# An attention step split into six parts that are hooked at different quarters of the input projection

## What was changed

The attention step `att:i` becomes six hooks at quarters of their own. In the kernel before, call i did the scores of step i, the division and the transposes of step i - 1 and the product with the values of step i - 2, three quarters apart. The rotary tables are made right after the first misc step (quarter 13, before 36), in another place of memory, with four more small ones for the sample rows. The sample rows of aq and ak are scaled by ScalarE out of PSUM and rotated at full width by three VectorE operations. The rounds begin at the same place, 14 of them two quarters apart and 18 one and a half apart; the merge stands at quarter 117, before at 121. The sample part of `idx_back` becomes a hook of its own.

```diff
-        at(21, "idx_score:1")
-        at(22, "gates")
-        at(23, "idx_score:2", "idx_sel:1")
+        at(20, "idx_score:1")
+        at(21, "idx_score:2", "idx_sel:1")
+        at(22, "idx_back_s")
+        at(23, "gates")
         at(31, "idx_score:3", "idx_sel:2")
-        at(36, "tables")
...
-        for g, quarter in (("aq", 55), ("ak", 70), ("av", 82), ("mq", 88), ("mk", 101)):
+        for g, quarter in (("aq", 70), ("ak", 82), ("av", 85), ("mq", 88), ("mk", 101)):
             at(quarter, f"samp:{g}")
-        for g, quarter in (("aq", 85), ("ak", 92)):
+        for g, quarter in (("aq", 72), ("ak", 84)):
             at(quarter, f"head_s:{g}")
             at(quarter + 6, f"back_s:{g}")
-        for i in range(H * NTT + 2):
-            at(57 + 3 * i, f"att:{i}")
-        for i in range(TOPK_S // 8):
-            at(56 + 2 * i, "rounds:1")
-        at(114, "ml_prep")
+        for i in range(H * NTT):
+            quarter = 57 + 3 * i
+            at(quarter, f"att_score:{i}")
+            at(quarter + 1, f"att_max:{i}")
+            at(quarter + 2, f"att_exp:{i}")
+            at(quarter + 4, f"att_norm:{i}")
+            at(quarter + 6, f"att_turn:{i}")
+            at(quarter + 8, f"att_value:{i}")
+        for i in range(14):
+            at(57 + 2 * i, "rounds:1")
+        for i in range(TOPK_S // 8 - 14):
+            at(85 + 3 * i // 2, "rounds:1")
+        at(113, "ml_prep")
...
-        at(121, "sidx_merge")
+        at(117, "sidx_merge")
...
         def act_samp(act, g):
...
+                bank = rd_bank(act, 0)
+                ss = tiny[0:B, 20:24]
+                for h in range(H):
+                    m = nc.scalar.activation(sq_head[0:B, h], bank[0:B, h * DH:(h + 1) * DH], ACT.Square, accum_out=ss[:, h:h + 1])
+                S(m)
+                S(nc.scalar.activation(ss, ss, ACT.Ln, bias=epsc[0:B], scale=1.0 / DH))
+                S(nc.scalar.activation(ss, ss, ACT.Exp, scale=-0.5))
+                for h in range(H):
+                    m = nc.scalar.activation(dst[:, h * DH:(h + 1) * DH], bank[0:B, h * DH:(h + 1) * DH], ACT.Identity,
+                                             scale=ss[:, h:h + 1])
+                S(m, bank_read[0])
...
         def vec_head_s(dve, g):
...
-            V(nc.vector.tensor_tensor(hs_tmp[:, 0], x, x, ALU.mult))
-            V(nc.vector.tensor_reduce(tiny[0:B, 20:24], hs_tmp[:, 0], AX, ALU.add), head_ss)
-            tab = [rope_ms[:, a].unsqueeze(1).to_broadcast([B, 4, DH // 2]) for a in range(2)]
-            vec_norm_rope(dve, x, hs_tmp[:, 0], hs_tmp[:, 1], x, (qg, kg)[g], tab, tiny[0:B, 20:24], rs_ready, g, B)
+            cos, sin = (rope_s[:, g, a].unsqueeze(1).to_broadcast([B, H, DH]) for a in range(2))
+            turned = x.rearrange("b h (a d) -> b h a d", a=2)[:, :, ::-1]
+            V(v.tensor_tensor(hs_tmp[:].rearrange("b h (a d) -> b h a d", a=2), turned,
+                              sin.rearrange("b h (a d) -> b h a d", a=2), ALU.mult))
+            V(v.tensor_tensor(x, x, cos, ALU.mult))
+            V(v.tensor_tensor(x, x, hs_tmp[:], ALU.add), rs_ready)
...
+        def pe_att_turn(pe, i):
+
+            pe.wait_ge(att_p, i + 1)
+            bank = pe_bank(pe, 0)
+            for kt in range(i % NTT + 1):
+                m = nc.tensor.transpose(bank[:, kt * P:(kt + 1) * P], aw[:, i % 2, kt * P:(kt + 1) * P], ident[:])
+            m.then_inc(bank_full[0], 1)
...
+        def vec_att_norm(dve, i):
+
+            v = nc.vector
+            n = (i % NTT + 1) * P
+            dve.wait_ge(att_exp, i + 1)
+            V(v.reciprocal(acol(i, 3), acol(i, 2)))
+            V(v.tensor_scalar(aw[:, i % 2, 0:n], aw[:, i % 2, 0:n], acol(i, 3), None, ALU.mult), att_p)
```

More of the change, by code:

```diff
@@ L129, in build @@
         rw = reg("rw", [P, 3, NTT, DH], 26976)
-        rope_g = reg("rope_g", [P, 2, 2, NTT, DH], 10368)
-        hs_tmp = reg("hs_tmp", [B, 2, NTT, DH], 5720)
-        sq_head = reg("sq_head", [P, NTT, DH], 6744)
+        rope_g = reg("rope_g", [P, 2, 2, NTT, DH], 5200)
+        rope_s = reg("rope_s", [B, 2, 2, DH], 10240)
+        hs_tmp = reg("hs_tmp", [B, H, DH], 11904)
+        sq_head = reg("sq_head", [P, NTT, DH], 11392)
         s_tok = reg("s_tok", [B, 3, MIX], 28512)
@@ L288, in at @@
             HOOKS.setdefault(divmod(quarter, 4), []).extend(steps)
-        at(13, "misc")
+        at(13, "misc", "tables")
         at(19, "idx_back")
-        at(21, "idx_score:1")
-        at(22, "gates")
-        at(23, "idx_score:2", "idx_sel:1")
+        at(20, "idx_score:1")
+        at(21, "idx_score:2", "idx_sel:1")
+        at(22, "idx_back_s")
+        at(23, "gates")
         at(31, "idx_score:3", "idx_sel:2")
-        at(36, "tables")
         for c, quarter in enumerate((24, 33, 41, 49)):
@@ L345, in build @@
         (misc_tok, gate_abs, gate_ln, iqT_ready, m_rot_ready, iwm_ready, rl_used, rl_ready, sg_full, ikc_full, rls_ready,
-         selB_ready, srow_ready, halves_ready, rows_found, rt_ready, rs_ready, head_x, head_ss, head_rstd,
+         selB_ready, srow_ready, halves_ready, rows_found, rt_ready, rs_ready, head_x,
          back_ready, sv_stored, stores, pidx_ready) = (sem(x) for x in (
              "misc_tok gate_abs gate_ln iqT_ready m_rot_ready iwm_ready rl_used rl_ready sg_full ikc_full rls_ready "
-             "selB_ready srow_ready halves_ready rows_found rt_ready rs_ready head_x head_ss head_rstd "
+             "selB_ready srow_ready halves_ready rows_found rt_ready rs_ready head_x "
              "back_ready sv_stored stores pidx_ready").split())
@@ L374, in pe_idx_back, with pe_idx_back_s @@
                 m.then_inc(bank_full[f % 2], 1)
+        def pe_idx_back_s(pe):
             bank = pe_bank(pe, 1)
@@ L484, in act_idx_back, with act_idx_back_s @@
                 act.sem_inc(iqT_ready, 1)
+        def act_idx_back_s(act):
             act.wait_ge(selB_ready, 1)
@@ L524, in act_sidx @@
             act.sem_inc(srow_ready, 1)
[L526 to L530, removed]
         def act_turn(act, name):
@@ L546, in act_samp @@
             dst = {"aq": sw[:], "ak": s_tok[:, 0], "av": sv[:], "mq": s_tok[:, 1], "mk": s_tok[:, 2]}[g]
-            S(nc.scalar.copy(dst, rd_bank(act, 0)[0:B, :]), bank_read[0])
-            if g in ("aq", "ak"):
+            if g not in ("aq", "ak"):
+                S(nc.scalar.copy(dst, rd_bank(act, 0)[0:B, :]), bank_read[0])
+            else:
+                bank = rd_bank(act, 0)
[9 more added lines that the diff above has]
+                S(m, bank_read[0])
                 act.sem_inc(samp_turned, 1)
@@ L730, in vec_sidx_lookup @@
                 V(v.tensor_copy(rowf[:], acc), rows_found)
[L732 to L739, removed]
         def vec_tables(dve):
             v = nc.vector
-            dve.wait_ge(rl_ready, 4 * (NTT - 1))
             for g, gain in enumerate((qg, kg)):
@@ L751, in vec_tables @@
                 V(v.tensor_tensor(sin[:, :, 1], rope_m[:, :, 1], low, ALU.mult))
+                low, high = (gain[0:B, a * DH // 2:(a + 1) * DH // 2] for a in range(2))
+                for a, part in enumerate((low, high)):
+                    V(v.tensor_tensor(rope_s[:, g, 0, a * DH // 2:(a + 1) * DH // 2], rope_ms[:, 0], part, ALU.mult))
+                V(v.scalar_tensor_tensor(rope_s[:, g, 1, 0:DH // 2], rope_ms[:, 1], -1.0, high, ALU.mult, ALU.mult))
+                V(v.tensor_tensor(rope_s[:, g, 1, DH // 2:DH], rope_ms[:, 1], low, ALU.mult))
         def vec_head(dve, g, h):
@@ L783, in pe_hooks @@
                     pe_idx_back(pe)
+                elif what == "idx_back_s":
+                    pe_idx_back_s(pe)
                 elif what == "idx_score":
@@ L791, in pe_hooks @@
                     pe_sidx(pe)
-                elif what == "att":
-                    pe_att(pe, int(arg))
+                elif what == "att_score":
+                    pe_att_score(pe, int(arg))
+                elif what == "att_turn":
+                    pe_att_turn(pe, int(arg))
+                elif what == "att_value":
+                    pe_att_value(pe, int(arg))
                 elif what == "ml_prep":
@@ L815, in act_hooks @@
                     act_idx_back(act)
+                elif what == "idx_back_s":
+                    act_idx_back_s(act)
                 elif what == "idx_score":
@@ L823, in act_hooks @@
                     act_sidx(act)
-                elif what == "att":
-                    act_att(act, int(arg))
+                elif what == "att_exp":
+                    act_att_exp(act, int(arg))
+                elif what == "att_turn":
+                    act_att_turn(act, int(arg))
+                elif what == "att_value":
+                    act_att_value(act, int(arg))
                 elif what == "ml_prep":
@@ L837, in act_hooks @@
                     act_back(act, ("aq", "ak").index(arg[:2]), int(arg[2]))
-                elif what == "head_s":
-                    act_rms_small(act, tiny[0:B, 20:24], DH, head_ss, ("aq", "ak").index(arg) + 1, head_rstd)
```

(51 more changed lines are left out.)

## What the kernel has to compute

```python
h = rms_norm(x, norm_mix)
z = h @ w_in                       # mq mk mv mo | gates | aq ak av | iq ik iw
a_q = rope(rms_norm(aq, q_norm), pos);  a_k = rope(rms_norm(ak, k_norm), pos)
i_q = rope(iq, pos);  i_k = rope(ik, pos)
score = einsum('qh,qhl->ql', iw, relu(einsum('qhd,ld->qhl', i_q, i_k)))   # causal
sel = top_k(score, 128)            # prompt;  top 256 of 1025 keys for each sample row
p = softmax(where(selected, a_q @ a_k.T * 128 ** -0.5, -inf))
y_a = p @ a_v
x = x + concat(y_m, y_a) @ w_out   # then cross-attention and the gated feed-forward part
```

## The kernel as it stood

| | us |
|---|---|
| time before, median of 3 runs (1247.2 to 1255.25) | 1250.96 |
| the profiled execution's own time | 1247.38 |
| its span | 1245.6 |
| PE busy in the span | 1100.2 (88%) |
| DVE busy | 571.0 (46%) |
| ACT busy | 485.3 (39%) |
| POOL busy | 399.4 (32%) |

### One profiled run, no edit

One profiled execution on the slowest core, in us unless ns is written; L12 is line 12 of the kernel. 1 busy time (PEld: TensorE's weight loads), 2 busy tenths in 40 slices (PEclk: granted clock), 3 DMA queues, 4 the chain that ended last, 5 costly groups with the idle time before them and its releaser, 6 DMA issues.

```text
span 1245.6 us, 19773 instructions
## 1 busy us (share of the span) xinstructions
PE 1100.2 (88%) x7798; PEld 964.9 (77%) x7798; DVE 571.0 (46%) x1048; ACT 485.3 (39%) x943; POOL 399.4 (32%) x200
## 2 busy tenths in 40 slices
PE   3999777758969969989789999789999999999997
PEld 3878676757844448779689766339999999998997
DVE  4469966776676765372222355603334334320000
ACT  5335354423345522422235533304454554533222
POOL 3412221211221225523222155303344343443441
PEclk9989899888877779889999999978999999999999
DMA  4323221121231246624511146621332323332332
GB/s 140 100 52 89 76 60 43 48 81 35 69 102 55 69 140 192 178 88 161 178 51 52 52 153 253 219 52 51 95 91 85 101 84 94 91 91 72 93 93 84
DMA packets 165330, 121.80 MB, mean 98 GB/s; under 512 B 7383, under 2 KB 154421, under 8 KB 164974
## 3 DMA queue, kind: packets, MB, share of 16 engines
q1 hardware_dynamic: 149536, 96.35, 25.7%
q10 hardware_dynamic: 12848, 14.08, 3.4%
q0 software_dynamic: 2880, 10.49, 3.0%
HBM read 111.81 MB, written 9.27 MB: 97 GB/s over the span
## 4 chain that ended last, share of the span: by engine, by line
PE 65%; DVE 16%; issue 9%; ACT 6%; DMA 2%; POOL 2%; ACTq 1%; DVEq 0%; POOLq 0%; SPq 0%
PE PS L243 42%; PE PS L2023 3%; PE PS L988 3%; DVE tk L647 1%; PE PS L2495 1%; DVE tiny L646 1%; PE PS L1983 1%; PE PS L1969 1%; PE PS L1458 1%; POOL wlo L1731 1%; PE PS L1289 1%; PE PS L1952 1%; PE PS L1029 1%; DVE sidx L683 1%; DMA ckv<-in_cache_mem_v 1%
## 5 line engine op out<-in xcount | busy, mean ns | idle before, releaser
L1731 POOL TENSOR_TENSOR wlo<-raw,whi 128x1024 fp32r<-128x1024 f32 x84 | 200.9, 2393 | 393.7 <-ACT whi L907 393.7
L243 PE MATMUL PS<-ahi,whi 128*128 128x260 f32 (+1 forms) x1408 | 298.4, 294 | 5.6 <-POOL wlo L1731 3.6
L243 PE MATMUL PS<-alo,whi 128*128 128x260 f32 (+1 forms) x1408 | 288.4, 287 | 0.0
L243 PE MATMUL PS<-ahi,wlo 128*128 128x260 f32 (+1 forms) x1408 | 288.2, 287 | 0.0
L907 ACT CAST whi<-raw 128x1024 fp32r<-128x1024 f32 x108 | 113.1, 1048 | 303.7 <-PE PS L243 255.3
L243 PEld LDWEIGHTS PS<-ahi,whi 128*128 128x128 f32 (+1 forms) x1408 | 223.4, 194 | 10.2 <-issue 9.2
L243 PEld LDWEIGHTS PS<-alo,whi 128*128 128x128 f32 (+1 forms) x1408 | 222.5, 193 | 0.0
L243 PEld LDWEIGHTS PS<-ahi,wlo 128*128 128x128 f32 (+1 forms) x1408 | 221.8, 192 | 0.0
L2875 POOL TENSOR_TENSOR wlo<-raw,whi 128x1024 fp32r<-128x1024 f32 (+1 forms) x31 | 73.9, 2383 | 256.7 <-ACT whi L2913 256.7
L2622 DVE SCALAR_TENSOR_TENSOR PS<-ub,cw,PS 128x512 f32<-128x512 f32 x44 | 33.2, 755 | 157.3 <-ACT PS L2600 157.3
L243 PE MATMUL PS<-gHi,whi 128*128 128x260 f32 x352 | 71.1, 283 | 0.0
(11 more groups left out here) (523 smaller groups left out, 1867.1 us busy)
## 6 DMA issues: line engine op xcount, KB each, us to landing
raw<-in_w_up SPq DMA_DIRECT2D x44, 512.0 KB, 3.8
raw<-in_w_in SPq DMA_DIRECT2D x30, 512.0 KB, 3.8
ckv<-in_cache_mem_v SPq DMA_DIRECT2D x8, 1024.0 KB, 5.6
raw<-in_w_down SPq DMA_DIRECT2D x16, 448.0 KB, 3.7
raw<-in_w_ck SPq DMA_DIRECT2D x8, 512.0 KB, 4.8
raw<-in_w_cv SPq DMA_DIRECT2D x8, 512.0 KB, 4.4
raw<-in_w_out SPq DMA_DIRECT2D x8, 512.0 KB, 4.1
ckv<-in_cache_mem_k ACTq DMA_DIRECT2D x4, 1024.0 KB, 8.2
```

The costliest lines, as they stand in the source:

```text
L243: ins = nc.tensor.matmul(out[0:m, half, 0:HALF], w[:, s, k, 0:m], x[:, k0 + k, half * HALF:(half + 1) * HALF], start=(first and k == 0 and ...
L1731: nc.gpsimd.tensor_tensor(wlo[:, s], raw[:, s], whi[:, s].bitcast(F32), ALU.subtract).then_inc(split_full[s], 1)
```

## On the chip

The edit saved 4.4% of the run time.

| | before | after |
|---|---|---|
| median time, us (4 runs each, side by side) | 1250.62 (1247.2 to 1255.25) | 1194.78 (1194.4 to 1201.02) |
| span of the profiled execution, us | 1245.6 | 1193.0 |
| PE busy in the span, us | 1100.2 | 1085.9 |

The ratio is 0.9563, with a 95% interval of 0.9519 to 0.9607: the change makes the kernel 55.8 us faster by the medians, and 52.6 us by the two spans (the profiled execution of the kernel before took 1247.38 us, 3.2 us less than its median). The forecast time was 1215 us, its range 1198 to 1238 us.

What follows compares the result with a forecast made beforehand. The input projection was meant to be TensorE-bound, but neither TensorE nor VectorE was full and time was lost in their hand-over. Savings of 25 + 8 + 4 - 1 = 36 us gave 1215 us, range 1198 to 1238 us.

Steps and rivals of the forecast that it cites:

- The sample rows: Input projection: sample rows held VectorE from 249.73 to 256.6 us, mostly inside the already counted 9.3 us wait; nothing added.
- the merge: Input projection: merging the row table four quarters earlier was to save 8 of 9.6 us of TensorE's waits.
- the split: Input projection: two quarters between VectorE's normalising and TensorE's probability transposes were to save 25 of 33.4 us of waits.
- the tables: Before the first rotation: moving the rotary tables to where VectorE waits was to save 4 us.
- ScalarE's longer sample step: Input projection: the extra sample work on ScalarE might take back 1 us of the gain.
- The strongest way to the other side: Input projection: VectorE stays behind, ScalarE holds back weight casts, waits only change names; 1256 us, no separate chance given.

## Afterwards

### Why the prediction was right in its direction and too small

**The main cause.** The kernel became faster (1250.62 to 1194.78 us, ratio 0.9563) mainly because the division and the transposes of an attention step no longer stand in the same quarter (a quarter is a fourth of the matmuls of one weight tile; after it each engine runs, in a fixed order, the pieces of other work that are hooked there). Before, TensorE waited 33.4 us for VectorE's divisions and VectorE 27.6 us for TensorE's scores, one after the other; after, the two waits are 0.6 and 0.3 us. That the split does it is shown from both sides: the split alone took the kernel from 1249.47 to 1216.86 us, and all of the change but the split left it at 1225.55 us, with 19.9 and 24.6 us of these mutual waits and the next stage beginning 27.4 us later than with the split. The rival, that VectorE simply had too much to do and its relief was what counted, would have wanted little from the split alone; VectorE's busy time with the split alone, from 60 us to the start of the next stage, was 229.2 us, no less than before (228.0 us), and that stretch was still 32.2 us shorter. The rest of the change is not nothing: without the split it brought the next stage forward by 22.8 us.

**The forecast time.** It was 1215 us, from a gain of 36 us, and the measured gain is 55.8 us; the time lies 3 us below the range. The direction and the place were right. In the stretch of the projection and the start of the next stage, where both traces were compared, the gain is 50.2 us: 39.1 us less idle time of TensorE, and 11.1 us less busy time. Of the other 5.6 us, 2.4 us lie behind that stretch, where nothing was changed, and 3.2 us are the distance of the kernel before's profiled execution from its median.

**The step that failed: TensorE's own time was taken as constant, and so put at nothing without a reason.** The sum was made of waits only. It forecast 36 us, and the idle time fell by 39.1 us; that these two lie so close is in part luck, since the merge and the tables, put at 12 us, were worth less and the sample rows, put at nothing, more (below). But the same 1783 matmuls also took 235.4 us in place of 246.5 us, while the mean granted clock of the stretch rose from 0.89 to 0.94. With the split alone it was already 237.1 us at 0.93. The clock accounts for most of the 11.1 us: by the two traces' records TensorE was busy at a granted clock of 0.50, the lower of its two levels, for 50.0 us before and 28.5 us after, and a pair of projection matmuls followed the last one after 0.44 us at 0.50 (at 228.22 and 228.66 us in the kernel before) and after 0.24 us at 1.00 (230.98 and 231.22 us), so that the 21.5 us less are worth an estimated 10 us. After a wait of 5.38 us in the kernel before, the first two pairs of projection matmuls took 0.78 and 0.46 us; with all but 1.43 us of that wait filled by other matmuls they took 0.49 and 0.41 us. That lower clock cost nothing that could be measured as long as the two engines waited for each other: with 210 idle transposes put into the waits of the kernel before, the clock between 180 and 300 us rose from 0.89 to 0.96 and the time did not move (1247.43 against 1248.4 us, ratio 0.9988, interval 0.9971 to 1.0004). So it could be collected only together with the waits. The division into 39.1 and 11.1 us is an account from the traces; a run with the split and a held-down clock was not made.

The Trainium skill's page "TensorE: Matmul & The Clock Gate", in the section "HAM oscillation — how this bites in real kernels", counts half of the time at the lower clock as extra time of the kernel. By that rule a rise of the mean clock from 0.89 to 0.96 over 120 us would be an estimated 8.4 us (a mean of 0.89 is 26.4 us at half clock, 0.96 is 9.6 us, and half of the difference counts). With the waits only filled, the measured gain was 1 us by the medians and within the noise; the measurement decides, and here, with TensorE waiting for VectorE again and again, the rule did not hold. Part of the lower clock fell into idle time anyway: of 27.3 us at 0.50 in that window TensorE was busy for 16.1 us.

**The split, forecast at 25 us.** The waits for the division fell by 26.7 us with the split alone (33.4 to 6.7), so the slack of two quarters was judged well. Other waits grew, and the idle time fell by 22.8 us; with 9.4 us of busy time the split alone is worth 32.2 us in the stretch.

**The sample rows, forecast at nothing.** The reason given was that their block on VectorE, from 249.73 us, lies inside the longest wait, 9.3 us, which was already counted. That reading is off by one wait: the block ran to 258.0 us and lies in a wait of 8.6 us that ended at 260.89 us, and the longest wait holds the second block, from 273.51 to 281.7 us:

```profile
284.80 1.12 PE L1023 MATMUL PS<-ident,aw 128*128 128x128 f32 x4 [9.33 <-DVE aw L1067]
```

Both waits were counted, so the reason itself stands, but it left out what the rows cost elsewhere. Putting the old sample step back into the kernel after made the next stage start 6.2 us later (1202.39 us against 1194.78 us). Two waits of TensorE returned: 4.5 us for a bank that ScalarE was late to free, because in its fixed order it first waited 6.83 us for VectorE's sums of squares, and 4.1 us for a bank that ScalarE still read for another head, because two hooks used it in the same quarter (55). That last wait stood in the kernel before as 4.1 us too, and the forecast passed it over; with the hook at quarter 70 it is gone.

**The merge, forecast at 8 us.** Its wait fell by 5.6 us (9.6 to 4.0). Four quarters are 48 matmuls, and these take 5.8 us: from the merge's matmul to the end of the projection there are 10.6 us after (297.36 to 308.00 us) and 4.9 us before (347.74 to 352.62 us). With the selection rounds and the merge at their old quarters the kernel took 1206.75 us (1202.87 to 1213.4), and the next stage began 7.5 us later.

**The tables, forecast at 4 us.** They were to go to a place where VectorE waits. The wait for the first rotated head did disappear, but with tables and first selections at their old quarters (1199.67 us, 1195.73 to 1201.84) the next stage began only 0.5 us later: TensorE waited 6.0 us more for the head and 3.3 us less for the indexer's scores, and was busy for 2.0 us less. At the new place the tables held VectorE for 5.6 us ahead of its work on the first of these scores; ScalarE waited 6.6 us for that work and TensorE 4.7 us for ScalarE.

The parts taken one by one, the same 50.2 us divided another way, are 32.2 (the split added to the kernel before) + 7.5 + 6.2 + 0.5 (the others taken out of the kernel after) = 46.4 us; the rest belongs to no single part. ScalarE's longer sample step, put at 1 us, shows as 3.2 us of waits.

**The strongest way to the other side** was that VectorE stays behind and the waits only change their names, put at 1256 us without a sum. VectorE did fill 91% of the time between 180 and 280 us, as feared, but TensorE filled 93% of it: here the two busy engines held each other up little, 0.6 and 0.3 us in division and scores.

### What to carry to other kernels

When a row of waits says that engine X waits for Y, look whether Y waits for X in the same stretch: if both do, and neither is full, they may be taking turns. Then try to put the hand-over some slots apart; here that was worth more than any other part, and a faster clock for TensorE alone was worth nothing. A short wait for a bank that a third engine still reads can be a collision of two hooks; here one of 4.1 us went away when one hook was moved. In the sum of such a change, compare TensorE's busy time too: with the waits gone the same matmuls can take less time, as the 11.1 us here, while a like rise of the clock with the loop left in place gave nothing.

### What had not been expected of the hardware

In the kernel before, with 210 transposes of a constant put into six of TensorE's waits for the division, the granted clock between 180 and 300 us rose from 0.89 to 0.96 and no time came back. Filled waits did not always keep the clock up: after 56 transposes and a remaining wait of 2.18 us, the first projection matmuls still took 0.78 and 0.64 us a pair, after 26 transposes and 1.43 us 0.49 and 0.41 us (start us, us, engine, line, names, count, idle time before and what ended it, in the run with the filled waits):

```profile
200.24 0.66 PE L1025 MATMUL PS<-ident,aw 128*128 128x128 f32 x4 [1.43 <-DVE aw L1069]
...
201.54 0.49 PE L243 MATMUL PS<-ahi,whi 128*128 128x260 f32 x2
201.87 0.41 PE L243 MATMUL PS<-alo,whi 128*128 128x260 f32 x2
...
260.65 0.69 PE L1025 MATMUL PS<-ident,aw 128*128 128x128 f32 x2 [2.18 <-DVE aw L1069]
...
262.70 0.78 PE L243 MATMUL PS<-ahi,whi 128*128 128x260 f32 x2
263.28 0.64 PE L243 MATMUL PS<-alo,whi 128*128 128x260 f32 x2
```

Which level of the clock that is can be read from short windows of the same run, over the slow rows and over the fast ones:

```profile
262.60:263.80 1.20, 1.20 (x8) 1.20 (x7) 0.97 (x4) 0.25 (x1) 0.00 (x0) 0.50 0.00 0
201.50:202.80 1.30, 1.30 (x13) 1.30 (x12) 1.20 (x6) 0.51 (x3) 0.00 (x0) 1.00 0.00 0
```

A pair in 0.64 us runs at a granted clock of 0.50, the lower level (1.2 GHz), a pair in 0.40 to 0.41 us at 1.00, the upper one (2.4 GHz).
